# Order of nine matmuls in a split fp32 product: column chunk outermost in place of part product outermost

**Trace summary.** The page is one execution under the profiler, slowest core; times in us unless marked ns, Lnnn a source line. Parts: engine busy times, 40 slices in busy tenths (PEclk is TensorE's granted clock), DMA queues, the critical chain, the costliest instruction groups (busy, mean ns, idle before and its releaser), DMA issues.

```text
span 2421.3 us, 36427 instructions
## 1 busy us (share of the span) xinstructions
PE 2369.4 (98%) x15001; PEld 2292.7 (95%) x15001; DVE 1376.1 (57%) x1943; ACT 806.2 (33%) x1432; POOL 218.3 (9%) x145
## 2 busy tenths in 40 slices
PE   8998898999999999999999999999999999999998
PEld 7998677999999999999999977999999999999997
DVE  4444666665555555555665677446555555555557
ACT  5333666432212222222235587222222222222224
POOL 3445001000000000000022044000000000000003
PEclk9999899999999999999999999999999999999999
DMA  5112100211111111111102010121111111111102
GB/s 157 54 53 70 36 14 10 70 53 53 52 36 51 35 35 52 52 52 35 35 1 67 28 30 11 44 70 58 47 35 52 52 38 49 35 35 52 52 1 76
DMA packets 108802, 111.13 MB, mean 46 GB/s; under 512 B 3448, under 2 KB 98719, under 8 KB 108716
## 3 DMA queue, kind: packets, MB, share of 16 engines
q1 hardware_dynamic: 103780, 107.47, 13.9%
q10 hardware_dynamic: 4936, 2.47, 0.4%
HBM read 99.98 MB, written 9.42 MB: 45 GB/s over the span
## 4 chain that ended last, share of the span: by engine, by line
PE 93%; DVE 3%; ACT 2%; issue 1%; POOL 1%; POOLq 0%; ACTq 0%; DVEq 0%
PE PS L240 80%; PE PS L375 2%; PE PS L2049 2%; PE PS L2471 1%; PE PS L2083 1%; PE PS L2408 1%; PE PS L2067 1%; PE PS L2251 1%; PE PS L2302 1%; PE PS L2427 1%; PE PS L1970 1%; PE PS L1952 0%; PE PS L2503 0%; PE PS L1935 0%; DVE nm L1465 0%
## 5 line engine op out<-in xcount | busy, mean ns | idle before, releaser
L240 PE MATMUL PS<-xhi,uphi_f 128*128 128x364 f32 x2064 | 456.5, 329 | 0.5 <-issue 0.5
L240 PE MATMUL PS<-xhi,uplo_f 128*128 128x364 f32 x2064 | 455.1, 329 | 0.0
L240 PE MATMUL PS<-xlo,uphi_f 128*128 128x364 f32 x2064 | 455.1, 329 | 0.0
L240 PEld LDWEIGHTS PS<-xhi,uphi_f 128*128 128x128 f32 x2064 | 357.9, 188 | 1.7 <-issue 0.7
L240 PEld LDWEIGHTS PS<-xhi,uplo_f 128*128 128x128 f32 x2064 | 357.9, 188 | 0.0
L240 PEld LDWEIGHTS PS<-xlo,uphi_f 128*128 128x128 f32 x2064 | 357.9, 188 | 0.0
L1672 DVE TENSOR_TENSOR resid<-PS,resid 128x728 f32<-128x728 f32 x320 | 216.8, 720 | 181.7 <-PE PS L240 181.7
L240 PE MATMUL PS<-hhi_f,dhi_f 128*128 128x364 f32 (+1 forms) x1008 | 222.9, 330 | 2.2 <-DVE hlo_f L1343 2.2
L240 PE MATMUL PS<-hlo_f,dhi_f 128*128 128x364 f32 (+1 forms) x1008 | 223.0, 330 | 0.0
L240 PE MATMUL PS<-hhi_f,dlo_f 128*128 128x364 f32 (+1 forms) x1008 | 222.7, 329 | 0.0
L1078 ACT COPY edge<-ext_f 128x4 f32 (+1 forms) x86 | 17.1, 198 | 530.5 <-DVE ext_f L1598 530.5
(11 more groups left out here) (335 smaller groups left out, 3344.2 us busy)
## 6 DMA issues: line engine op xcount, KB each, us to landing
graw<-in_w_up SPq DMA_DIRECT2D x22, 1024.0 KB, 5.0
vraw<-in_w_up SPq DMA_DIRECT2D x22, 1024.0 KB, 5.0
draw<-in_w_down SPq DMA_DIRECT2D x22, 1024.0 KB, 4.8
wraw<-in_w_in_even SPq DMA_DIRECT2D x16, 512.0 KB, 3.8
wraw<-in_w_in_odd SPq DMA_DIRECT2D x10, 512.0 KB, 4.2
out_y_prompt<-yN SPq DMA_DIRECT2D x8, 512.0 KB, 2.8
xnat<-in_x_prompt SPq DMA_DIRECT2D x3, 1024.0 KB, 6.2
op_raws<-in_w_out_odd SPq DMA_DIRECT2D x12, 256.0 KB, 3.0
```

Source lines behind the costliest of these rows:

```text
L240: last = nc.tensor.matmul(PS[:, 3 * s + c, 0:width], w, x[:, a:a + width], start=(k == 0 and n == 0), stop=(k == nk - 1 and n == 2))
```

**Timings so far.**

- time, median of 3 runs: 2424.11 us (2423.05 to 2425.82)
- profiled execution: span 2421.3 us, 36427 instructions (its own time is not listed apart from the three above)
- PE (TensorE matmul) busy: 2369.4 us, 98%, x15001
- PEld (weight load) busy: 2292.7 us, 95%, x15001
- DVE / ACT / POOL busy: 57% / 33% / 9%
- chain that ended last: PE 93%, DVE 3%, ACT 2%, issue 1%, POOL 1%
- mean granted TensorE clock: 0.992 of full speed

**Reference program.**

```python
z = h @ w_in (+ b_in)                      # input projection of each mixer
out = concat([a, p]) @ w_out               # output projection (odd layer: o @ w_out)
def conv_ffn(x, hist, w_up, conv_w, conv_b, w_down):
    up = x @ w_up                          # 1024 -> 5632
    ext = concat([hist, up], axis=1)
    c = conv_b + ext[:, 0:S] * conv_w[0]   # and two more taps
    gate, val = split(c, 2)
    return (silu(gate) * val) @ w_down     # 2816 -> 1024
```

**Change tried.** The two loops of `products` change places. Before, each part product ran over the three chunks: the same weights three times in a row, and three banks in turn. After, each chunk gets its three part products one after the other: three matmuls in a row into one bank, with the weights in the order high, high, low. The nine matmuls, their operands and their start and stop flags are the same, and so is the order in which each bank's sum is built. The last matmul of the nine is the same one.

```diff
         def products(s, k, nk, wh, wl, xh, xl):
 
-            for n, (w, x) in enumerate(((wh, xh), (wh, xl), (wl, xh))):
-                for c, (a, width) in enumerate(CHUNKS):
+            for c, (a, width) in enumerate(CHUNKS):
+                for n, (w, x) in enumerate(((wh, xh), (wh, xl), (wl, xh))):
                     last = nc.tensor.matmul(PS[:, 3 * s + c, 0:width], w, x[:, a:a + width],
                                             start=(k == 0 and n == 0), stop=(k == nk - 1 and n == 2))
             return last
```

**Predicted.** The prediction took TensorE as the limit, with the matmuls of `products` 80% of the chain. Its terms summed to 0 to -1 us, giving 2423.5 us, within 2420.0 to 2427.5, no measurable difference.

**Outcome.** Change in run time: -0.54%.

The kernel with the change takes 2411.11 us (median of 4, 2410.52 to 2414.91), against 2424.31 us before (median of 4). The ratio is 0.9946, with a 95% interval of 0.9934 to 0.9958: faster by 13.2 us, where no difference was forecast. The profiled execution took 2410.84 us and has a span of 2408.9 us, 12.4 us less than before, at a mean granted clock of 0.991.

What follows compares the result with a forecast made beforehand.

Steps and rivals of the forecast that it cites:

- these matmuls are 80% of the chain: Matmuls of `products`: about 1937 us of the chain that ended last, so whatever the new order does to their pace counts in full.
- Additions in a row into one bank: In `products`, three matmuls in a row add into one bank; it would matter only if an accumulation waited for the one before.
- a repeated load of the same weights: In `products`, weights change more often; it would matter only if repeats were cheaper, but L240 has as many loads as matmuls.
- two ways in which the change can act: In `products`: three matmuls in a row add into one bank, and weights change more often; the sum was 0 to -1 us.
- the value product that ends each FFN: L2302, said to run the new order already at the same shapes, at the FFN's pace within the timeline's resolution.
- The 0.4 ns that were set aside: Pace difference between L2302 and the FFN stretch; if real, 5 us over the matmuls of `products`, of which a small part was taken.
- The model's 72 matmuls: L2302 between 1233.25 and 1245.22 us in the kernel before: 166.3 ns each, taken as the pace of the new order.
- The rival: On TensorE, more frequent weight changes lower the granted clock by 0.005, costing about 12 us, to 2436 us; slower by over 0.2%: 0.06.

**Why the prediction was wrong.**

**The main cause.** The change lets TensorE run its nine matmuls in 1487 ns instead of 1500, because the moving operand is read in another order: three reads of one column chunk (high, low and high part) and then the next chunk, in place of a new chunk with every matmul. In a window of 600 us inside an FFN, 3633 matmuls start instead of 3601. With only the moving operands (and the banks that go with them) in the new order and the weight loads in the old sequence, the window holds 3633; with both operands in the new order and the banks in the old one, 3633; with only the banks in the new order, 3601; with only the weight loads in the new order, 3601. So neither the bank order nor the sequence of weights is needed for the gain or brings it alone; at these widths the new order of the moving reads is in every kernel that holds 3633 and in none that holds 3601. This order changes three things at once: which start column follows which, which width follows which, and how high and low part take turns. No run separates them.

**Where in the nine it sits.** In the long stretches the trace gives the distance of single starts. In the old order they are 165.0, 167.5 and 167.5 ns, three times over, 500 ns for each three. In the new order the three of the first chunk take 500 ns as before, the second chunk takes 492.5 (its last matmul 161.7) and the third 494.2 (its middle one 159.2). With the old bank order, and with the old sequence of weights, the nine distances are the same as these to 0.1 ns.

**What was right.** TensorE bounds the kernel, these matmuls are 80% of the chain, and whatever their pace does counts in full. No instruction came or went. Additions in a row into one bank do not wait for each other (4410 matmuls took 734.99 us with either bank order), and a repeated load of the same weights is not cheaper (734.99 us with either sequence of weights): both were argued from a trace and are now shown.

**The step that failed.** The prediction named two ways in which the change can act, the bank and the sequence of weights, and left out the third, the order in which the moving operand is read. It then said that the kernel already ran the new order, in the value product that ends each FFN, found its pace equal to that of the other matmuls within the resolution of the timeline, and concluded that the order does not matter. But that product is not the new order. Its weights come high, high, low, yet it stays in one chunk and one bank for 24 matmuls, over all k tiles, while the changed function goes to the next chunk after three. The trace after shows that its pace was no measure of the new order: 48 of its matmuls kept their 7.99 us, 166.5 ns each, while the changed ones beside them went from 166.7 to 165.2 ns. It also shows that the gain does not simply grow as the chunk changes less often: 24 reads in a row are slower than three. That the 24 in a row are what made the model fail is not shown, for even the new order itself kept the old pace in two stretches.

**The 0.4 ns that were set aside.** The model's 72 matmuls took 166.3 ns each, against 166.7 for the others, and the prediction called this equal within the resolution. The timeline has steps of 0.01 us, which is 0.14 ns for each of 72, so the 0.4 ns were there to be read. The same rows gave 166.0 ns per matmul for the chunks of 364 columns and 166.7 for the one of 360: fewer columns and more time. The prediction priced the 0.4 ns at 5 us if real, and kept almost none of it. A pace that does not follow the column count says that something other than columns sets it, and then an order of the same columns may change it. The real size was 1.5 ns per matmul, 17 us by the share of the chain, of which 13.2 us arrived.

**What did not happen.** The rival was a fall of the granted clock by 0.005 as the weights change more often. The mean went from 0.992 to 0.991, and long stretches stand at 1.00 in both traces. Two short stretches got less of the full clock than before, which gave back 3.3 us. The order is not needed for either. Four experiments that reorder the FFN alone run the code of before up to the first of these stretches, and it took 1.99 us in two of them and 3.44 and 3.45 in the others. The second took 7.70 us in the old order with chunks of 368, 368 and 352 columns, and 6.16 us with the new moving reads in the FFN.

**What other chunks show.** With chunks of 368, 368 and 352 columns the old order takes 1490 ns for nine (ratio to before 0.9947) and the new order 1480 ns (ratio 0.9905). At 2.4 GHz the 3 x 1088 columns alone are 1360 ns; so a matmul has 15.6 ns on top in the old kernel, 14.1 ns with the change, 14.4 ns with these chunks alone, and 13.3 ns with both, about as much as a matmul of 384 columns has in the kernel before (13.1 ns). Widths and starts of the chunks changed together, so it is not shown which of them counts.

The Trainium skill, in TensorE: Matmul & The Clock Gate, section Back-to-back issue gap, gives N/2.4 + 2.5 ns for an isolated warm matmul, an estimate of 154 ns for 364 columns, and says that in a stream of loads and matmuls both set the spacing. The trace shows 166.7 and 165.2 ns, over 10 ns more than that estimate, and the runs decide.

**What stays open.** How the reads of one chunk after another cost or save these few ns is not shown. The quick pace is not a matter of the order alone. With the change, the 252 matmuls of the first output projection ran in the new order at the old pace, 41.99 us both times, and with chunks of 368, 368 and 352 columns they took 41.44 us. The last 126 of the first FFN's down product did not gain either: once at full clock, nine of them took 1500 ns in both traces. It looks like a rhythm that a stretch falls into and keeps; what decides into which one was not tried.

The Trainium skill, in SBUF — State Buffer, section Door 1: The DMA port swizzle, says that a step to a new 16-byte line of SBUF is paid for. All chunk starts here (columns 0, 364, 728 and 0, 368, 736, at 4 bytes each) and all widths are multiples of 16 bytes, so that sentence alone does not tell the two sets of chunks apart, and no run here shows what does.

**What to carry to other kernels.**

Where TensorE is busy without a gap, count matmul starts in a fixed window: their distance beyond the columns at the granted clock is time of which another order of the moving reads, or other chunks (here with widths and starts that are multiples of 16 columns), can give back a part: here 15.6 ns became 13.3. Both are free to try; here they brought 0.5% each and 0.95% together. A piece of the same kernel is a model for a new order only if every stream of it, weights, moving operand and output, comes in that order, and one short piece may still mislead: 252 matmuls in the new order ran at the old pace.

**What was not expected of the hardware.**

In the old order a chunk of 360 columns took 167.5 ns, and the two chunks of 364 took 165.0 and 167.5 ns; 384 columns took 173 ns. The pace of one sequence of matmuls, with the same shapes at the same clock, stood at 166.7 ns in one stretch and at 165.2 ns in another of the same execution.
